# A hybrid RWKV-7 / short-convolution layer stack on one core: the scan in 16 overlapped half steps, the modulation sums on TensorE

## The chip, the cores and the metric

One core of one Trainium2 chip. The metric is the device time of one execution in microseconds, the median of the runs. The profile is one execution taken by the hardware profiler.

## What is computed

Two layers over 256 context tokens and 256 latent tokens of width 1024. Each layer forms modulation columns from `c` and `c_ctx`, projects the modulated input to 3456 columns, runs the RWKV-7 time mixing in both directions (8 heads of 64) and a short convolution, projects back, normalises, and runs a feed-forward (dense in layer 0, top 2 of 8 experts in layer 1).

```python
def step(s, inp):
    w_t, k_t, v_t, kk_t, b_t = inp[:5]
    sa = jnp.einsum("bhvk,bhk->bhv", s, -kk_t)
    s = s * w_t[:, :, None, :] + sa[..., None] * b_t[:, :, None, :] + v_t[..., None] * k_t[:, :, None, :]
    y = jnp.einsum("bhvk,bhk->bhv", s, inp[5]) if readout else None

ml = jnp.split((jax.nn.silu(c) @ w_mod[l] + b_mod[l])[:, None, :], 6, axis=-1)
mc = jnp.split(jax.nn.silu(c_ctx) @ w_mod[l] + b_mod[l], 6, axis=-1)
```

## The kernel before, in words

All activations stay in SBUF with the features on the partitions and the tokens in the free dimension. Five engine programs are written out by hand and meet at semaphores. Each queue runs in order.

Weights come in units of 1 MB through a ring of four slots (`units`, issued by SP in one fixed order, each as soon as the slot's earlier content is declared free). A projection or feed-forward unit is split into a high part by ScalarE (`split_hi`, L302) and a low part by GpSimd (`split_lo`, L308), and TensorE multiplies it as three single-pass products (`three`, L338 to L340). 24 units of the feed-forward and 12 of the first projection have a slab of `w_mod` beside them (128 input rows by 2048 output columns; `beside`, `acc_unit`; two beside each of units 1 to 4 of the projection, one beside units 6 to 13). Forty such slabs make five of the six thirds of the modulation; the first third is multiplied by `mod_first` from whole columns.

Before, VectorE works on a slab (`mod_sums`, L325 and L329): for both streams it multiplies the slab by one column of silu(c) per partition and adds it to `ACC`, two operations of 128x2048. After eight slabs TensorE sums over the partitions (`mod_reduce`, L1643: 16 products of 256 columns, each to a strip of 32 output rows), ScalarE copies the rows out, `mod_turn` (L1652) transposes them, and VectorE's `mod_cols` (L1275, L1282) writes the columns. In the feed-forward, VectorE also multiplies the gates (L1575, L1581), takes the low parts (L1585) and adds the down products to `FACC` (L1561, L1565) out of four banks.

The scan treats 128 tokens a step, 8 steps a layer (4 forward, 4 backward; the context tiles first). In layer 1 the context tiles have no read-out. A step has two halves q of four heads each, with a working set `wk[q]` and four PSUM banks each, and both halves go through every stage together: scores (L1752), masks (VectorE, L1446), transposes (L1761 to L1765), the values' product (L1773), then the inverse of a unit triangular 128x128 matrix for each head, built up from 32x32 blocks. That inverse takes four level rounds: a transpose of T (L1783), 16 squares of 32x32 (L1796), two copies on ScalarE (L1140, L1141), 16 squares (L1815) and an add on VectorE (L1459). A fifth round joins the blocks to 64 (L1788, L1806, L1808, with GpSimd's copies L964), then 64x64 products (L1823, L1831) join them to 128. Then come the solve against 128 columns (L1839), products for the read-out and the state (L1848 to L1889), and VectorE's state update (L1513 to L1517). The next step's exponentials are staged by ScalarE (L1101 to L1103) and VectorE (L1423 to L1427).

An fp32 product appears as two matmul instructions, a transpose as one.

Of the kernel before, what the change touches and what calls it, by code (L numbers as in the profile page):

```python
# [14 lines left out]
def hybrid_kernel(nc, x, c, ctx, c_ctx, w_mod, b_mod, w_in, rk_w0, rk_w2, rk_a0, rk_a2, rk_kk, rk_ka, rk_rk, rk_g2,  # L15
# [9 lines left out]
    P = 128  # L25
# [7 lines left out]
    HS = 64  # L33
# [17 lines left out]
    with es:  # L51
# [27 lines left out]
        cs = sb("cs", [P, 2 * KD + 62])  # L79
        one = 2 * KD + 30  # L80
# [76 lines left out]
        BS = area(o_stage + 1536, NP, P)  # L157
        KS = area(o_stage + 2048, NP, P)
        MI = area(o_stage + 3584, NH, HS)
        AR = area(o + 23040, 2, NP, 2, P)  # L160
        MC = area(o + 23040 + 2048, NP, HS)
        mt = area(o_mix + 1536, NP, HS)
        wk = []
        for q in range(2):
            b = o_ring + q * 6144
            wk.append({
                "S1": area(b, 2, 2, 2, P), "S2": area(b + 1024, 2, 2, 2, P),
                "XA": area(b + 2048, 4, P), "UW": area(b + 2560, 4, P), "TF": area(b + 3072, 4, P),
                "TW": area(b + 3584, 4, HS), "X6": area(b + 3840, 4, HS),
                "LM": area(b + 4096, 5, 4, 32), "YW": area(b + 4096, 4, P),  # L170
                "LC": area(b + 4736, 4, 32), "T": area(b + 4864, 4, 32), "TB": area(b + 4992, 4, 32),
                "XS": area(b + 5120, 4, 32), "X5": area(b + 5248, 2, 32),
                "BT": area(b + 5312, 2, P), "KT": area(b + 5568, 2, P), "GT": area(b + 5824, 2, P)})
# [48 lines left out]
        def acc_unit(m, k):  # L222

            l, part = m // 3, m % 3
            index["acc", m, k] = len(units)
            w = w_mod[l][P * k:P * (k + 1), 2 * D * part:2 * D * (part + 1)]
            units.append((w.rearrange("(k p) n -> p k n", p=P), 1, 2 * D,
                          (("mod_acc", acc_count(m, k)),)))

        def acc_count(m, k):  # L230

            return (KD + 1) * (m - 1) + k + 2
# [77 lines left out]
        ACC = area(o_mix, 2, 2 * D)  # L310

        reduce_at = {4: 3, 8: 4, 12: 5}

        def mod_sums(dve, key):

            for m, k in beside.get(key, ()):
                if k == 0:

                    if m == 1:
                        dve.wait_ge(sem("xT"), KD)  # L320
                    if m == 3:
                        dve.wait_ge(sem("mix_lo"), KD)
                    if m > 1:
                        wait(dve, "mod_mm", 7 + m)
                    nc.vector.memset(ACC[:], 0.0).then_inc(sem("mod_acc"), 1)  # L325
                wait(dve, "mod_acc", acc_count(m, k) - 1)
                wait_unit(dve, ("acc", m, k))
# [45 lines left out]
        for l_ in range(L):  # L373
            for st_ in range(8):
                ybefore[l_, st_] = yn
                yn += reads_out(l_, st_)
            YTOT.append(2 * yn)

# [484 lines left out]
        def _(sp):  # L863
            for i, (src, nk, nm, _) in enumerate(units):
# [3 lines left out]
                for l in range(L):  # L868
                    if i == index[("out", l, 0)]:
                        sp.wait_ge(sem("y_done"), YTOT[l])  # L870
                        sp.wait_ge(sem("state_done"), 16 * (l + 1))
# [9 lines left out]
        def _(pool):  # L881
# [18 lines left out]
            link(nc.gpsimd.memset(cs[:], 0.0))  # L900
            nc.gpsimd.memset(cs[:, one:one + 1], 1.0).then_inc(sem("consts"), 1)
# [22 lines left out]
            for l in range(L):  # L924
                for u in range((NCT + 1) // 2):
                    split_lo(pool, split_of["in", l, u])
                wait(pool, "mod_mm", (8 + 2, 8 + 5)[l])

# [13 lines left out]
                for q in range(2):  # L942
                    nc.gpsimd.memset(wk[q]["GT"], 0.0).then_inc(sem("zeroed"), 1)

                for st in range(8):
                    d, cn = st // 4, 8 * l + st
                    for q in range(2):
                        w, n = wk[q], 2 * cn + q + 1
                        if st % 4 == 0:
                            wait(pool, "pe_uw", n - 2)  # L950
                            nc.gpsimd.memset(w["TF"], 0.0)
                            nc.gpsimd.memset(w["TW"], 0.0).then_inc(sem("zeroed"), 1)
                        pool.wait_ge(sem("act_lc"), n)
                        wait(pool, "pe_y", 2 * ybefore[l, st] + q - 1)
                        link(nc.gpsimd.tensor_tensor(w["LM"], w["LC"][:, None].to_broadcast([P, 5, 4, 32]),  # L955
                                                     level_c[:, d, :, None].to_broadcast([P, 5, 4, 32]), ALU.mult))
                        nc.gpsimd.tensor_tensor(w["LM"][:, 0], w["LM"][:, 0],
                                                ident_c[:, None].to_broadcast([P, 4, 32]), ALU.add) \
                            .then_inc(sem("pool_lm"), 1)
                    for q in range(2):  # L960
                        w, n = wk[q], 2 * cn + q + 1
                        pool.wait_ge(sem("dve_t"), (6 * cn + 4) * 2 + q + 1)
                        f, g = pairs32(d)[0]
                        link(nc.gpsimd.tensor_copy(w["TW"][blk(f), :, 32 * (f % 2):32 * (f % 2) + 32], w["T"][blk(f)]))  # L964
                        nc.gpsimd.tensor_copy(w["TW"][blk(g), :, 32 * (g % 2):32 * (g % 2) + 32], w["T"][blk(g)])                             .then_inc(sem("pool_lm"), 1)
                        pool.wait_ge(sem("pool_lm"), 4 * cn + 2 + q + 1)
# [19 lines left out]
        def _(act):  # L986
# [27 lines left out]
            def mod_rows(m):  # L1014
                wait(act, "mod_mm", 8 + m)
                wait(act, "mod_T", m)
                act.activation(mrow[:], bank[6][:], ACT.Copy).then_inc(sem("mod_rows"), 1)
# [21 lines left out]
            for l in range(L):  # L1039
# [30 lines left out]
                act.wait_ge(sem("zeroed"), 7 * l + 1)  # L1070
# [33 lines left out]

                act.wait_ge(sem("q_done"), l + 1)
                stage(8 * l, 0)
                for st in range(8):
                    d, cn = st // 4, 8 * l + st
                    src, dst = halves(d)
                    for q in range(2):  # L1110
                        w, n, b = wk[q], 2 * cn + q + 1, 4 * q
                        wait(act, "pe_s1", n)
                        lc = w["LC"].rearrange("s (p h) t -> s p h t", h=2)
                        for i in range(4):
                            diag = ps[blk(i), b:b + 2, :].rearrange("s h (p c) -> s p h c", p=2)[:, :, :, blk(i)]
                            ins = act.activation(lc[blk(i)], diag, ACT.Copy)  # L1116
                        ins.then_inc(sem("act_lc"), 1)
                    for q in range(2):
                        w, b = wk[q], 4 * q
                        n = 2 * cn + q + 1  # L1120
# [874 lines left out]
```

## Time and profile before

| | us |
|---|---|
| median of 3 runs | 3100.59 (3099.98 to 3100.67) |
| the profiled execution | 3106.15 |
| its span, first to last instruction | 3104.4 |
| mean granted TensorE clock | 0.897 |
| TensorE busy | 2693.6 |
| VectorE busy | 2035.0 |
| ScalarE busy | 1437.0 |
| GpSimd busy | 1463.6 |

A clock of 1.00 is 2.4 GHz and one of 0.50 is 1.2 GHz; these are the two levels, and a value between is a mean over time. Busy times of different engines overlap, so they do not add up to the span. Idle time of an engine costs something only where it lies on the chain of waits that sets the end.

### The profile page before, as it was taken

Reading aid. Unit: us, or ns where it says so; the run is one execution under the profiler, and the core shown is the slowest. Engines: PE = TensorE matmul, PEld = TensorE weight load, DVE = VectorE, ACT = ScalarE, POOL = GpSimd, SP = SyncE. Lnnn points to the kernel's source line nnn. Section 1 sums busy time; section 2 is a strip of 40 time slices with the busy share of each in tenths; the row PEclk is TensorE's granted clock in tenths of the full one; section 3 lists DMA queues with packets and bytes.
Section 4 is the critical chain, followed back from the end, with each engine's and each line's share of the span. In section 5 each row is a group of like instructions: output and inputs, shape, how many; then the busy total and the mean of one; then the engine's idle time right before and its main releaser. Section 6 shows DMA issues by size and latency. Waiting matters only on the chain.

```text
span 3104.4 us, 56153 instructions
## 1 busy us (share of the span) xinstructions
PE 2693.6 (87%) x22507; PEld 2153.6 (69%) x22507; DVE 2035.0 (66%) x2196; ACT 1437.0 (46%) x1971; POOL 1463.6 (47%) x698
## 2 busy tenths in 40 slices
PE   5895878878988989879678877999999999999998
PEld 3683766645777767667466666878778787787876
DVE  3987334454948483434643436888888888888886
ACT  2232333333221222144434334777767677676775
POOL 3343011122434343324411132877868778687785
PEclk9997667779999999989677688999999999999999
DMA  6530000021433343211000015999989999899994
GB/s 219 177 141 11 3 3 2 3 76 61 176 109 140 118 149 114 90 55 55 5 3 3 3 56 196 366 324 348 339 322 365 324 350 339 324 362 323 349 344 151
DMA packets 255372, 535.10 MB, mean 172 GB/s; under 512 B 9664, under 2 KB 83664, under 8 KB 250064
## 3 DMA queue, kind: packets, MB, share of 16 engines
q1 hardware_dynamic: 252048, 528.51, 48.0%
q10 hardware_dynamic: 3136, 3.85, 0.4%
q8 instruction: 146, 2.39, 0.3%
q14 instruction: 42, 0.34, 0.0%
HBM read 531.28 MB, written 1.05 MB: 171 GB/s over the span
## 4 chain that ended last, share of the span: by engine, by line
PE 46%; POOL 21%; issue 15%; DVE 14%; ACT 4%; DMA 1%; ACTq 0%; POOLq 0%; DVEq 0%; SPq 0%
POOL unit_lo L487 20%; PE bank L338 9%; PE bank L340 9%; PE bank L339 9%; DVE arena L329 4%; PE bank L1839 2%; PE bank L1783 2%; DVE arena L1446 2%; PE bank L1796 1%; PE bank L1752 1%; PE bank L1773 1%; PE bank L1815 1%; PE bank L1823 1%; PE bank L1856 1%; POOL w_lo L308 1%
## 5 line engine op out<-in xcount | busy, mean ns | idle before, releaser
L487 POOL TENSOR_TENSOR unit_lo<-arena,unit_hi 128x512 fp32r<-128x512 f32 x378 | 910.7, 2430 | 298.2 <-ACT unit_hi L475 298.0
L487 DVE TENSOR_TENSOR unit_lo<-arena,unit_hi 128x1536 fp32r<-128x1536 f32 x378 | 814.0, 2165 | 168.8 <-ACT unit_hi L475 168.4
L475 ACT ACTIVATE unit_hi<-arena 128x2048 fp32r<-128x2048 f32 x378 | 723.8, 1918 | 271.1 <-PE bank L340 271.1
L308 POOL TENSOR_TENSOR w_lo<-arena,w_hi 128x2048 fp32r<-128x2048 f32 x78 | 383.1, 4912 | 618.6 <-ACT w_hi L302 618.6
L338 PE MATMUL bank<-h_hi,w_hi 128*128 128x512 f32 (+1 forms) x1008 | 387.4, 384 | 53.7 <-DVE h_lo L1287 41.3
L338 PE MATMUL bank<-unit_hi,x_hi 128*128 128x512 f32 x1008 | 399.1, 396 | 13.6 <-POOL unit_lo L487 7.1
L340 PE MATMUL bank<-unit_hi,x_lo 128*128 128x512 f32 x1008 | 394.3, 391 | 0.0
L339 PE MATMUL bank<-unit_lo,x_hi 128*128 128x512 f32 x1008 | 393.3, 390 | 0.0
L340 PE MATMUL bank<-h_hi,w_lo 128*128 128x512 f32 (+1 forms) x1008 | 377.1, 374 | 0.0
L339 PE MATMUL bank<-h_lo,w_hi 128*128 128x512 f32 (+1 forms) x1008 | 374.8, 372 | 0.0
L329 DVE SCALAR_TENSOR_TENSOR arena<-arena,cs 128x2048 f32<-128x2048 f32 x80 | 299.1, 3779 | 7.8 <-DMA arena<-in_w_mod_dram 7.4
L302 ACT ACTIVATE w_hi<-arena 128x2048 fp32r<-128x2048 f32 x78 | 147.1, 1887 | 255.1 <-PE bank L340 230.0
L338 PEld LDWEIGHTS bank<-h_hi,w_hi 128*128 128x128 f32 x1008 | 193.7, 192 | 100.7 <-issue 42.3
L338 PEld LDWEIGHTS bank<-unit_hi,x_hi 128*128 128x128 f32 x1008 | 189.2, 188 | 69.2 <-issue 16.5
L340 PEld LDWEIGHTS bank<-unit_hi,x_lo 128*128 128x128 f32 x1008 | 189.3, 188 | 41.2
L340 PEld LDWEIGHTS bank<-h_hi,w_lo 128*128 128x128 f32 x1008 | 192.7, 191 | 36.0
L339 PEld LDWEIGHTS bank<-h_lo,w_hi 128*128 128x128 f32 x1008 | 193.8, 192 | 34.2 <-issue 1.9
L339 PEld LDWEIGHTS bank<-unit_lo,x_hi 128*128 128x128 f32 x1008 | 189.5, 188 | 35.4
L338 PE MATMUL bank<-unit_hi,gate_hi 128*128 128x512 f32 x504 | 201.3, 399 | 0.0
L340 PE MATMUL bank<-unit_hi,gate_lo 128*128 128x512 f32 x504 | 197.3, 392 | 0.0
L339 PE MATMUL bank<-unit_lo,gate_hi 128*128 128x512 f32 x504 | 196.8, 390 | 0.0
L955 POOL TENSOR_TENSOR arena<-arena,level_c 128x640 f32<-128x640 f32 x32 | 49.3, 1540 | 248.2 <-ACT arena L1116 188.9
(313 smaller groups left out, 4032.8 us busy)
## 6 DMA issues: line engine op xcount, KB each, us to landing
arena<-in_moe_w_dram SPq DMA_DIRECT2D x378, 1024.0 KB, 5.1
arena<-in_w_mod_dram SPq DMA_DIRECT2D x48, 1024.0 KB, 5.5
arena<-in_ffn_w_dram SPq DMA_DIRECT2D x42, 1024.0 KB, 5.0
arena<-in_w_in_dram SPq DMA_DIRECT2D x26, 1024.0 KB, 5.4
arena<-in_w_out_dram SPq DMA_DIRECT2D x8, 1024.0 KB, 9.3
arena<-in_ctx_dram ACTq DMA_DIRECT2D x1, 1024.0 KB, 11.1
arena<-in_x_dram ACTq DMA_DIRECT2D x1, 1024.0 KB, 13.6
arena<-in_w_in_dram SPq DMA_DIRECT2D x2, 512.0 KB, 3.9
```

The lines of the kernel that those rows point to most:

```text
L302: act.activation(split_views(key)[0], slot_view(key), ACT.Copy).then_inc(sem("w_hi"), 1)
L308: pool.tensor_tensor(lo, slot_view(splits[i][0]), hi, ALU.subtract).then_inc(sem("w_lo"), 1)
L329: ins = nc.vector.scalar_tensor_tensor(out=ACC[:, stream], in0=slot_view(("acc", m, k))[:, 0, :], scalar=cs[:, 2 * k + stream:2 * k + stre ...
L338: nc.tensor.matmul(out_, ah, bh, start=(first and i == 0), stop=False)
L339: nc.tensor.matmul(out_, ah, bl, start=False, stop=False)
L340: ins = nc.tensor.matmul(out_, al, bh, start=False, stop=(last and i == n - 1))
L475: act.activation(moe_split(j)[0], moe_slot(j), ACT.Copy).then_inc(sem("w_hi"), 1)
L487: eng.tensor_tensor(MWL[j % MSPLIT][:, cols], raw, MWH[j % MSPLIT][:, cols], ALU.subtract) \
L955: link(nc.gpsimd.tensor_tensor(w["LM"], w["LC"][:, None].to_broadcast([P, 5, 4, 32]), level_c[:, d, :, None].to_broadcast([P, 5, 4, 32]), ...
L1446: ins = nc.vector.tensor_tensor(w[nm][:, 0:nar, h].rearrange("s a p n -> s p a n"), pk(b + h, 2, 2, P)[:, :, 0:nar], mask, ALU.mult)
L1783: mm_t(bank[b + 2][:, P:2 * P], w["T"].rearrange("s e t -> s (e t)"), ident)
L1839: ins = mm(pk(b, 4, P)[:, i], w["TF"][:, i], w["XA"][:, i], start=True, stop=True)
```

## The change

The modulation: `mod_sums`, `ACC` and `mod_reduce` go. `mod_step` on TensorE multiplies each slab at the end of the unit that it lies beside, four fp32 products of 512 columns, accumulating over eight slabs in bank 6 or 7. The slab's slot is free when these are done. The down products of the feed-forward use three banks (4, 5, 7) instead of four.

The scan: the two halves of a step become two of 16 half steps (`SITEMS`). TensorE's order is written out: the levels of half step i, and between their products the solve, read-out and state of i - 1 (in levels 1 and 2), and the scores, the z sum and the transposes of i + 1 (in levels 3, 4 and 5). ScalarE, VectorE and GpSimd follow the same order. The algebra after the inverse is another: z = inverse x (masked scores x values + a x state), 64 columns a head instead of 128, and the read-out and the new state follow from z directly, without the matrices `XA`, `UW`, `GT`, `YW` and `MI`. `MC` becomes a block-diagonal matrix of 128x128 for each pair of heads. `BK` and `AR` have two buffers, and GpSimd instead of VectorE stages them from the second step on. T is transposed to other columns of the same bank. The number and form of the 32x32 squares in a level stay the same.

```diff
-        reduce_at = {4: 3, 8: 4, 12: 5}
-        def mod_sums(dve, key):
...
-                for stream in range(2):
-                    ins = nc.vector.scalar_tensor_tensor(out=ACC[:, stream], in0=slot_view(("acc", m, k))[:, 0, :],
-                                                         scalar=cs[:, 2 * k + stream:2 * k + stream + 1],
-                                                         in1=ACC[:, stream], op0=ALU.mult, op1=ALU.add)
-                ins.then_inc(sem("mod_acc"), 1)
+        turn_at = {4: 3, 8: 4, 12: 5}
+        mod_bank = (6, 6, 7, 6, 6, 6)
+        turn_bank = (7, 6, 7, 6, 6, 6)
...
+                def stage(st):
+                    d, tj, cn = st // 4, TILE(st), 8 * l + st
+                    tok = slice(tj * P, (tj + 1) * P)
+                    pool.wait_ge(sem("ex"), cn + 1)
+                    wait(pool, "pe_tk", 2 * (cn - 1))
+                    nc.gpsimd.tensor_tensor(BK[:, st % 2, 0], BV[:, d, :, tok], EX[:, 1], ALU.mult)
+                    nc.gpsimd.tensor_tensor(BK[:, st % 2, 1], KDIR[:, d, :, tok], EX[:, 1], ALU.mult)
+                    if st >= 2 and reads_out(l, st - 2):
+                        pool.wait_ge(sem("pe_y"), reads(l, 2 * st - 3))
+                    ins = nc.gpsimd.tensor_tensor(AR[:, st % 2, :, 0], KKN[:, :, tok], EX[:, 2], ALU.mult)
+                    if reads_out(l, st):
+                        ins = nc.gpsimd.tensor_tensor(AR[:, st % 2, :, 1], R[:, :, tok], EX[:, 0], ALU.mult)
+                    ins.then_inc(sem("staged"), 1)
+                zero_t(0)
+                masked_levels(0)
+                for i in range(SITEMS):
+                    if i == 0 or i in (7, 8):
+                        zero_t(i + 1)
+                    if i % 2 == 0 and i // 2 < 7:
+                        stage(i // 2 + 1)
+                    if i + 1 < SITEMS:
+                        masked_levels(i + 1)
+                    half(i)
...
+                stage(8 * l + 1, 1)
+                corner(0)
+                z_in(0)
+                turned_bk(0)
+                for i in range(SITEMS):
+                    level_x(i, 1)
+                    if i:
+                        z_out(i - 1)
+                    level_x(i, 2)
+                    if i % 2 and i // 2 < 6:
+                        stage(8 * l + i // 2 + 2, i // 2 + 2)
+                    level_x(i, 3)
+                    if i + 1 < SITEMS:
+                        corner(i + 1)
+                    level_x(i, 4)
+                    if i + 1 < SITEMS:
+                        z_in(i + 1)
+                    level_x(i, 5)
+                    if i + 1 < SITEMS:
+                        turned_bk(i + 1)
+                    join32(i)
+                    level_x6(i)
+                z_out(SITEMS - 1)
...
+                first_t(0)
+                for i in range(SITEMS):
+                    if i:
+                        join64(i - 1)
+                    level_t(i, 1)
+                    level_t(i, 2)
+                    if i:
+                        read_out(i - 1)
+                        state(i - 1)
+                    if i >= 8 and i % 2 == 0:
+                        bonus(i // 2 - 4)
+                    level_t(i, 3)
+                    if i + 1 < SITEMS:
+                        masks(i + 1, "S2")
+                    level_t(i, 4)
+                    if i + 1 < SITEMS:
+                        masks(i + 1, "S1")
+                    full_t(i)
+                    if i + 1 < SITEMS:
+                        first_t(i + 1)
+                join64(SITEMS - 1)
+                read_out(SITEMS - 1)
...
+            def mod_step(key):
+                for m, k in beside.get(key, ()):
+                    wait_unit(pe, ("acc", m, k))
+                    if k == 0:
+                        wait(pe, "mod_rows", m)
+                        pe.wait_ge(sem("mod_cols"), (1, 1, 1, 2, 4, 5)[m])
+                    wv = slot_view(("acc", m, k))[:, 0, :].rearrange("p (h q n) -> p q h n", h=2, q=4)
+                    for q in range(4):
+                        ins = mm(bank[mod_bank[m]][32 * q:32 * q + 32, :], cs[:, 2 * k:2 * k + 32], wv[:, q],
+                                 start=(k == 0), stop=(k == KD - 1))
+                    ins.then_inc(sem("mod_mm"), 1)
...
+                    for e in range(4):
+                        p, h = e // 2, e % 2
+                        ins = mm(zi[:, p, 64 * h:64 * h + 64], w["S2"][:, 0, h, p],
+                                 VTK[:, TILE(st), 2 * q + p, 64 * h:64 * h + 64], start=(e == 0),
+                                 stop=(st % 4 == 0), skip_group_check=True)
+                    if st % 4:
+                        for p in range(2):
+                            ins = mm(zi[:, p], AR[:, st % 2, 2 * q + p, 0], MC[:, 2 * q + p], start=False, stop=True,
+                                     skip_group_check=True)
+                    ins.then_inc(sem("pe_ax"), 1)
...
+                    for e in range(4):
+                        p, h = e // 2, e % 2
+                        ins = mm(pk(4 * q, 8, HS)[:, e], w["TF"][:, e], w["ZI"][:, p, 64 * h:64 * h + 64],
+                                 start=True, stop=True)
+                    ins.then_inc(sem("pe_z"), 1)
...
+                    w, y_ = wk[q], pk(4 * q + 1, 2, P)
+                    if st % 4:
+                        for p in range(2):
+                            mm(y_[:, p], MC[:, 2 * q + p], AR[:, st % 2, 2 * q + p, 1], start=(p == 0), stop=False,
                                skip_group_check=True)
+                    for p in range(2):
+                        for h in range(2):
+                            mm(y_[64 * h:64 * h + 64, p], VTK[:, TILE(st), 2 * q + p, 64 * h:64 * h + 64],
+                               w["S2"][:, 1, h, p], start=(st % 4 == 0 and p == 0), stop=False, skip_group_check=True)
...
+                    pe.wait_ge(sem("act_z"), SITEMS * l + i + 1)
+                    if not reads_out(l, st):
+                        return
+                    for p in range(2):
+                        for h in range(2):
+                            ins = mm(y_[64 * h:64 * h + 64, p], w["ZS"][:, p, 64 * h:64 * h + 64], w["S1"][:, 1, h, p],
                                      start=False, stop=True, skip_group_check=True)
+                    ins.then_inc(sem("pe_y"), 1)
...
+                    w, m_ = wk[q], pk(4 * q + 2, 2, P)
+                    for p in range(2):
+                        mm(m_[:, p], w["BKT"][:, 2 + p], VTK[:, TILE(st), 2 * q + p], start=(p == 0), stop=False,
+                           skip_group_check=True)
+                    for p in range(2):
+                        ins = mm(m_[:, p], w["BKT"][:, p], w["ZS"][:, p], start=False, stop=True, skip_group_check=True)
+                    ins.then_inc(sem("pe_m"), 1)
...
+                scores(0)
+                z_sum(0)
+                turn_bk(0)
+                for i in range(SITEMS):
+                    level_x(i, 1)
+                    if i:
+                        solve(i - 1)
+                    level_u(i, 1)
+                    if i:
+                        read_values(i - 1)
+                    level_x(i, 2)
+                    if i:
+                        read_z(i - 1)
+                        state(i - 1)
+                    level_u(i, 2)
+                    level_x(i, 3)
+                    if i + 1 < SITEMS:
+                        scores(i + 1)
+                    level_u(i, 3)
+                    level_x(i, 4)
+                    if i + 1 < SITEMS:
+                        z_sum(i + 1)
+                    level_u(i, 4)
+                    level_x5(i)
+                    if i + 1 < SITEMS:
+                        turn_bk(i + 1)
+                    join32(i)
+                    level_x6(i)
+                    join64(i)
+                solve(SITEMS - 1)
+                read_values(SITEMS - 1)
+                read_z(SITEMS - 1)
...
-                            if g + 1 in reduce_at:
-                                pe.wait_ge(sem("mod_cols"), reduce_at[g + 1] + 1)
                             for m in range(KD):
-                                wait(pe, "ffn_acc", KD * g + m - 3)
+                                wait(pe, "ffn_acc", KD * g + m - 2)
                                 col = slice(m * P, (m + 1) * P)
-                                three(bank[4 + m % 4][:], [((wh[:, i, col], wl[:, i, col]),
+                                three(bank[(4, 5, 7)[(KD * g + m) % 3]][:], [((wh[:, i, col], wl[:, i, col]),
                                                             (GH[(2 * g + i) % 4], GL[(2 * g + i) % 4]))
                                                            for i in range(2)]).then_inc(sem("ffn_y"), 1)
+                            mod_step(key)
```

## Rows read from the trace of the kernel before

**Rows 1.** Busy time by stage: stretch, length; PE, PEld, DVE, ACT, POOL busy; clock; DMA.
```profile
62.70:241.80 179.10, 163.62 (x724) 128.11 (x724) 150.85 (x78) 47.36 (x53) 61.96 (x12) 0.95 0.41 143
...
298.20:648.30 350.10, 285.53 (x6512) 236.86 (x6513) 143.07 (x368) 134.13 (x502) 42.91 (x70) 0.71 0.01 3
...
759.00:1302.00 543.00, 491.52 (x2123) 395.00 (x2124) 352.40 (x280) 116.58 (x107) 208.51 (x41) 0.95 0.36 125
...
1508.90:1815.80 306.90, 248.49 (x6320) 204.25 (x6321) 120.88 (x341) 127.03 (x486) 42.95 (x70) 0.72 0.01 3
```

**Rows 2.** Groups by line, 759 to 1302 us: count, busy, mean ns, idle before.
```profile
L338 PE MATMUL bank<-g_hi,w_hi 128*128 128x512 f32 x224 | 96.1, 429 | 49.4 <-DVE arena L1565 34.3 <-DVE arena L1561 6.3 <-DVE mc L1282 5.7
...
L1643 PE MATMUL bank<-arena,cs 128*32 128x256 f32 x96 | 5.9, 384 | 0.0
...
L329 DVE SCALAR_TENSOR_TENSOR arena<-arena,cs 128x2048 f32<-128x2048 f32 x48 | 204.1, 4292 | 0.1
```

**Rows 3.** Waits of PE, 62 to 242 us: total us, times, longest.
```profile
PE bank L1643 <- DVE arena L329: 8.9, 1, 8.9
PE bank L338 <- POOL w_lo L308: 5.2, 1, 5.2
```

**Rows 4.** Timeline of DVE in a down unit without sums ahead: start, us.
```profile
1254.67 0.69 DVE L1565 TENSOR_TENSOR arena<-arena,bank 128x512 f32<-128x512 f32 x1 [0.67 <-PE bank L340]
1256.03 0.69 DVE L1565 TENSOR_TENSOR arena<-arena,bank 128x512 f32<-128x512 f32 x1 [0.67 <-PE bank L340]
```

**Rows 5.** Timeline of PE at the end of the first projection.
```profile
239.46 0.40 PE L340 MATMUL bank<-h_hi,w_lo 128*128 128x512 f32 x1
239.79 1.97 PE L1643 MATMUL bank<-arena,cs 128*32 128x256 f32 x32
```

**Rows 6.** The chain of waits through one scan step, 386 to 432 us.
```profile
386.65 2.81 PE bank L1752 x24
...
395.96 3.31 PE bank L1773 x16
...
408.08 1.11 issue
...
413.56 0.40 PE bank L1783
...
418.37 1.58 PE bank L1831 x15
419.95 3.71 PE bank L1839 x16
...
426.32 1.09 PE bank L1856 x8
```

**Rows 7.** Busy time in stretches of that step and of the feed-forward.
```profile
393.60:424.30 30.70, 25.85 (x686) 20.62 (x684) 8.95 (x26) 12.36 (x47) 1.13 (x4) 0.50 0.01 3
424.30:431.50 7.20, 7.00 (x98) 6.23 (x98) 3.56 (x10) 2.49 (x8) 0.00 (x0) 0.99 0.00 0
817.00:823.80 6.80, 3.62 (x9) 2.85 (x10) 5.57 (x6) 0.00 (x0) 0.38 (x1) 0.50 0.79 289
```

**Rows 8.** Timeline of one level round, one half.
```profile
401.72 0.47 PE L1783 MATMUL bank<-keep,arena 128*128 128x128 f32 x1
...
402.13 0.41 PE L1796 MATMUL bank<-arena 32*32 32x32 f32 x32
...
402.76 0.28 ACT L1140 ACTIVATE arena<-bank 128x128 f32<-128x128 f32 x1
...
402.92 0.29 ACT L1141 ACTIVATE arena<-bank 128x128 f32<-128x128 f32 x1
403.26 0.50 PE L1815 MATMUL bank<-arena 32*32 32x32 f32 x32
...
403.86 0.29 DVE L1459 TENSOR_TENSOR arena<-arena,bank 128x128 f32<-128x128 f32 x1 [1.60 <-PE bank L1815]
```

More of the change, by code:

```diff
@@ L377, in hybrid_kernel, with reads @@
             YTOT.append(2 * yn)
+        SITEMS = 16
+        updates, un = {}, 0
+        for l_ in range(L):
+            for st_ in range(8):
+                for q_ in range(2):
+                    un += st_ % 4 != 3
+                    updates[l_, st_, q_] = un
+        UTOT = [updates[l_, 7, 1] for l_ in range(L)]
+        def reads(l, i):
+            return 2 * ybefore[l, i // 2] + i % 2 + 1
         def CTOK(l, ct):
@@ L1330, in _ @@
                 s0 = split_of[("in", l, 0)]
-                for u in range(2):
-                    mod_sums(dve, ("in", l, u))
                 for ct in range(NCT):
@@ new lines, in bonus @@
+                def bonus(j):
+                    rtok = LTOK(l)
+                    wait(dve, "staged", 8 * l + 4)
+                    link(nc.vector.tensor_tensor(RTB[:, j, rtok], KDIR[:, 0, j, rtok], KDIR[:, 1, j, rtok], ALU.add))
+                    nc.vector.scalar_tensor_tensor(out=RTB[:, j, rtok], in0=R[:, j, rtok], scalar=pcol(l, "rk", j),
+                                                   in1=RTB[:, j, rtok], op0=ALU.mult, op1=ALU.mult) \
+                      .then_inc(sem("bonus_in"), 1)
@@ L1634, in mod_first @@
                     ins.then_inc(sem("mod_mm"), 1)
-            def mod_reduce(m):
-                wait(pe, "mod_acc", acc_count(m, KD - 1))
-                wait(pe, "mod_rows", m)
-                for u in range(8):
-                    q, half = u % 4, u // 4
-                    for s in range(2):
-                        ins = mm(bank[6][32 * q:32 * q + 32, 256 * half:256 * half + 256], cs[:, one - s:one - s + 32],
-                                 ACC[:, s, 256 * u:256 * (u + 1)], start=(s == 0), stop=(s == 1))
-                ins.then_inc(sem("mod_mm"), 1)
+            def mod_step(key):
[9 more added lines that the diff above has]
+                    ins.then_inc(sem("mod_mm"), 1)
             def mod_turn(m):
@@ new lines, in level_x @@
+                def level_x(i, k):
+                    w, b, n = wk[i % 2], 4 * (i % 2), SITEMS * l + i + 1
+                    turn_t(i, k)
+                    pe.wait_ge(sem("pool_lm"), n)
+                    for r in range(4):
+                        for t in range(4):
+                            e = (t + r) % 4
+                            ins = mm(ps[blk(e), b + t, part(0)], w["LM"][blk(t), k, e], w["T"][blk(t), e],
+                                     start=True, stop=True)
+                    ins.then_inc(sem("pe_x"), 1)
@@ new lines, in join64 @@
+                def join64(i):
+                    w, b, n = wk[i % 2], 4 * (i % 2), SITEMS * l + i + 1
+                    src, dst = halves(i // 8)
+                    pe.wait_ge(sem("act_xs"), 6 * n)
+                    pe.wait_ge(sem("dve_t"), 6 * n)
+                    for e in range(4):
+                        ins = mm(pk(b + 3, 8, HS)[src, 4 + e], w["X6"][dst, e], w["TF"][dst, e, dst],
+                                 start=True, stop=True)
+                    ins.then_inc(sem("pe_u"), 1)
```

684 lines of the change are left out of this document (257 added, 427 removed).

## The prediction

> **What bounds the kernel now.** I read the table by stage first [rows 1]. The expert layer after 1815.8 us is not touched by the change, so it is left out. The stages that are touched are the first input projection (179 us), the dense feed-forward of layer 0 (543 us) and the two scans (350 and 307 us). In the projection and the feed-forward TensorE is busy for over 90% of the time at a granted clock of 0.95, with VectorE beside it at 151 and 352 us. In the scans TensorE is busy for 81% at a clock of only 0.71. Then the groups of the feed-forward [rows 2]: the products on g_hi stand still for 49.4 us, put down to VectorE's L1565, L1561 and L1282. VectorE owes that time to 48 sums of L329 at 4.3 us each, which stand ahead of those lines in its queue. So the feed-forward is TensorE's at its unhindered pace, plus stalls that VectorE causes. In the projection the waits name the same cause: 8.9 us for L329 and 5.2 us for a split on GpSimd [rows 3]. Last comes the chain of waits through one scan step, 386.65 to 431.5 us [rows 6]. It passes through every stage one after the other: scores, masks, four level rounds, joins, the solve, the read-out and the state. Nothing of the next step lies beside it. From the scores to the end of L1773, ahead of the first level, 12.6 us pass. From 393.6 to 424.3 us, which holds the levels, TensorE has 1.2 GHz, and after the solid block of solve products (L1839) it has 2.4 GHz [rows 7].
>
> **Part 1, the modulation.** Forty weight slabs are now multiplied on TensorE, four products of 512 columns each, one for each strip of 32 output rows, instead of two VectorE passes each. Price: the nearest row is the reduction L1643, 16 products of 256 columns on the same strips in 1.97 us [rows 5], so 4096 columns; a slab streams 2048 columns: 1.0 us. From the other side, if the strips did not overlap: one fp32 product of 128 columns takes 0.27 us at 2.4 GHz (L1856, four in 1.09 us [rows 6]), and 16 times that is 4.4 us a slab. I take 1.0, because the L1643 row is the same shape.
>
> Feed-forward: 42 units of 48 products. Unhindered, VectorE takes one bank of six products every 1.36 us [rows 4], that is 0.227 us a product and 457 us for 2016. Of the 543 us, 49.4 are the stalls and 5.9 the three reductions [rows 2], and 31 are left: some 6 for the start and the turns, up to 25 for the slow clock after a stall (I take 20), as in 817 to 823.8 us [rows 7], where TensorE is busy for 3.6 of 6.8 us at 1.2 GHz. Gone: 49.4 + 20 + 5.9. Added: 24 slabs x 1.0, and I keep 2 for late slabs. Net -49. The third accumulator bank fewer costs nothing: VectorE needs 0.69 us a bank [rows 4], and three banks of 1.36 us give it 4.1 us for the three operations of that length that it still has from the w3 unit. A slab's slot now comes free when TensorE reaches the end of its unit, not early by VectorE. That moves the loads behind it to that point: two of 1 MB at 289 GB/s [rows 7] are 7.3 us, against two units or 22 us until the split is needed: hidden.
>
> Projection: gone are 8.9 + 5.2 us of waits [rows 3], about 4 us of slow clock (0.95 on average [rows 1]), and the two reductions (3.9). Added: 16 x 1.0, and, as units 1 to 4 carry two slabs, their splits come about a microsecond late, 3 in all. Net -3. After it VectorE's convolution no longer waits for the last reduction: -1. Part 1: -53.
>
> **Part 2, the scan.** Each step's two halves were interleaved. Now 16 half steps run one after the other, each with the rest of its neighbours' work put into its waits. One level of one half, at 1.2 GHz [rows 8]: turn 401.72, squares 402.13, two copies from 402.76 to 403.21, second squares 403.26, add 403.86 to 404.15, so the next turn at 404.20: 2.5 us, of which TensorE stands 0.8 us for ScalarE and 0.6 for VectorE. Interleaved, a round took 3.7 to 4.0 us for both. So the bare levels get longer by 4 x 0.6 us a half step; what is put in the gaps must pay for it.
>
> Put in, at 1.2 GHz, by [rows 6]: solve, 4 products of L1773's kind, 1.7 us; values, 2 of L1839's kind and 4 half-size ones at half of its 0.46, 1.9; read-out (4 half-size) and state (4 full), 2.9; scores 3.7 (1.9 at 2.4 GHz); z sum 2.6. Beyond their gaps: 0.9 + 1.4 + 2.1 + 2.9 + 1.8 = 9.0. The joins: 413.56 to half of L1831 at 419.16, 5.6 us; the masks and transposes on VectorE, which is busy for 41% of the scan [rows 1], lie beside them. So 4 x 2.5 + 9.0 + 5.6 = 24.5, less 0.9 on average for first and last tiles: **23.6 us at 1.2 GHz**. At 2.4 GHz, dense work at 0.59 of that (0.27 to 0.46 us a product [rows 6]): 9.1 + 3.6 + 4.6 - 0.5 = **16.7**. Without read-out (half of layer 1): 19.6 and 14.7. Before, a half step took 21.9 (350.1 / 16).
>
> The clock is the unknown. In before it is low in the levels, high after solid 128-wide work. Now solid work (state, scores, z sum) stands between levels 2 and 4 of every half step, and little in joins and level 1. I take half and half, 20.1, and 18.9 without read-out, where there is less solid work. Layer 0: 16 x 20.1 + 3 for both ends = 325, -25. Layer 1: 8 x 20.1 + 8 x 18.9 + 3 = 315, +8. Part 2: -17, with ends -133 (all at 2.4 GHz) and +73 (all at 1.2 GHz). GpSimd takes over the staging, four products of 128x512 a step: it has 43 us of work in 350 [rows 1], and what it stages is needed a half step later, so even 10 us a step are hidden. ScalarE's copies drop in number. Memsets and copies before the scan go, some four a layer at 0.3 to 0.4 us (L1459's 0.29 [rows 8] is the nearest): -3 in all.
>
> A switch from 128-row work to strips costs little here: L1643 starts 0.33 us after the L340 before it, where such products follow at 0.23, so 0.1 us [rows 5]. The Trainium skill (TensorEngine Tiling, Key Properties) says that a change of tiling mode drains TensorE. By that rule each block put between squares pays twice, 12 switches a half step x 0.1 us x 32 = 38 us more, an estimate, and the sum would be 3065. The level's price in [rows 8] has such switches in it already, unseen, so I leave them out.
>
> **Sum.** 3104.4 - 53 - 17 - 3 = 3031 us of span; the profiled execution's 3106.15 is 5.6 above the median of the runs, 3100.59, so the median is 3.8 below the span: 3027.
>
> **Rivals.** *High clock:* the solid work in every half step keeps 2.4 GHz throughout. 3104.4 - 56 - 133 - 3.8 = 2912. For: the step's last 7.2 us, mixed small products, stayed at 0.99 [rows 7]. Against: the levels always fell to 1.2. The Trainium skill (TensorE: Matmul & The Clock Gate, What's actually happening) says that activity releases the throttle; by that rule the denser mix would rather be here.
> *Low clock, the other side:* the blocks are too short, and TensorE stays at 1.2 GHz in both scans. 3104.4 - 56 + 73 - 3.8 = 3118, slower. It decides once a half step averages over (657 + 56 - 6) / 32 = 22.1 us. For: 3.3 us of L1773 from 395.96 did not raise the clock. Against: L1839 did [rows 6, 7].
> *Strips do not overlap:* 40 x 3.4 = 136 more, 3163. Against: [rows 5].
> *Issue gaps:* rounds in before lose up to 1.1 us to issue, once in a round of some 130 small products [rows 6]. A half step has about 385 products: if the gaps stay, 3 x 1.1 x 32 = 105 more, 3133. Against: 128 products now take over 6 us instead of 4, so the supply has time.
> That the change does not do what it says I rule out: the queues' order is written out and the added waits all point to work that lies earlier.
>
> **Numbers.** Forecast 0.67 (its own range 2960 to 3085, from the bounds of the clock share and the 38 us), high clock 0.12, low clock 0.10, strips 0.03, gaps 0.05, anything else 0.03. 0.2%, 6 us, is about what a measurement of this kernel can tell from no change. Faster 0.67 + 0.12 = 0.79; within it 0.05 (a fifth of low clock, and the rest); slower 0.16. The range takes in most of high clock and the space towards no change: 2925 to 3100.
>
> **What would show it.** Right: feed-forward stage about 494 us with no wait on L1565 over 1 us; TensorE's slab products in blocks of about 1 us; VectorE's 299 us of L329 gone; half steps of 19 to 21 us with the clock changing within each; issue gaps rare. Wrong: a slab block of 3 us; a scan clock at 0.5 or near 1.0 throughout; half steps over 22 us; waits on w_lo in the projection over 2 us each.

## The result, and the profile after

The changed kernel takes 3163.16 us (median of 4 runs, 3156.2 to 3164.9), the kernel before 3100.63 us on the same chip. The ratio is 1.0197, with a 95% interval from 1.0179 to 1.0214: slower by some 62 us, where 73 us less were forecast. The profiled execution took 3164.9 us, its span is 3163.1.

Two lines of the page of after, busy tenths and granted clock in 40 slices of 79 us:

```profile
PE   5995788777899999796778777999999999999998
...
PEclk9996666669999999897565558999999999999999
```

The clock stays low in two places, slices 4 to 9 and 20 to 24. Those are the two scans; slices 17 and 19, at 0.8 and 0.7, lie between the feed-forward and layer 1's scan, where TensorE also waits. The table by stage (length; busy time of PE, PEld, DVE, ACT and POOL; granted clock; DMA share, GB/s) answers to [rows 1]:

```profile
62.70:240.80 178.10, 173.06 (x788) 125.86 (x788) 40.09 (x47) 47.70 (x54) 54.70 (x13) 0.99 0.42 144
294.20:688.50 394.30, 311.00 (x6096) 238.86 (x6096) 108.96 (x288) 104.55 (x373) 78.49 (x98) 0.61 0.01 2
799.00:1297.00 498.00, 495.04 (x2223) 382.59 (x2224) 147.31 (x237) 118.35 (x108) 189.52 (x42) 1.00 0.40 138
1499.00:1875.00 376.00, 299.67 (x5960) 233.20 (x5960) 95.85 (x284) 105.90 (x377) 75.60 (x98) 0.55 0.01 3
```

The feed-forward went from 543 to 498 us at a clock of 1.00. Layer 0's scan went from 350.1 to 394.3, layer 1's from 306.9 to 376.0 (373.6 from its first score to the first product behind it). The first part of the change gained about what it was forecast to gain; the second lost 111 us (657.0 us for both scans before, 767.9 now).

Groups of the changed feed-forward by line, and the waits of TensorE in the changed projection, against [rows 2, 3]:

```profile
L313 PE MATMUL bank<-g_hi,w_hi 128*128 128x512 f32 x224 | 88.2, 394 | 0.0
...
L1648 PE MATMUL bank<-arena,cs 128*32 128x512 f32 x192 | 25.6, 605 | 0.0
```

```profile
PE bank L313 <- DVE h_lo L1292: 12.6, 4, 11.4
PE bank L313 <- POOL w_lo L303: 2.6, 2, 1.6
```

The 49.4 us ahead of the g_hi products are 0.0, and 24 slabs (192 records) cost 25.6 us, 1.07 each.

Now one half step of the changed scan, as the chain of waits has it (start us, us, what). Only VectorE, ScalarE and issue pieces between products are time in which TensorE stands:

```profile
367.55 0.40 PE bank L1775
367.96 0.34 PE bank L1784 x24
368.30 1.90 PE bank L1845 x8
370.20 0.34 PE bank L1794 x25
370.54 1.15 PE bank L1856 x4
371.69 1.05 PE bank L1860 x8
372.74 0.41 PE bank L1775
373.15 0.34 PE bank L1784 x25
373.49 1.05 PE bank L1871 x8
374.54 1.15 PE bank L1881 x4
375.70 0.85 PE bank L1884 x4
376.55 0.51 PE bank L1794 x25
...
377.08 0.29 DVE arena L1436
377.37 0.33 DVE arena L1461
377.70 0.19 DVE arena L1475
...
378.52 0.30 DVE arena L1479
...
378.96 2.00 PE bank L1739 x16
...
382.22 0.69 DVE arena L1421
...
382.96 1.12 PE bank L1752 x8
...
386.38 0.69 DVE arena L1421
...
387.12 1.13 PE bank L1766 x4
...
389.77 1.13 PE bank L1826 x8
...
391.36 1.11 PE bank L1836 x8
```

Read it in three blocks. From 367.55 to 377.06 the solve (L1845), the values, read-out and state products lie between the squares without a gap. Then come three stands that my sum did not have: for the state update (L1475, L1479) ahead of the scores L1739, for a mask (L1421) ahead of the z sum L1752, and for the other mask ahead of the turns L1766. The last block is the joins. The busy time of the same pieces, with the clock:

```profile
367.55:372.74 5.19, 5.19 (x87) 4.17 (x86) 0.71 (x2) 0.83 (x3) 0.00 (x0) 0.50 0.00 0
372.74:377.06 4.32, 4.15 (x82) 3.17 (x81) 0.00 (x0) 2.00 (x5) 0.00 (x0) 0.50 0.02 4
377.06:378.96 1.90, 0.60 (x34) 0.40 (x34) 1.67 (x6) 0.45 (x2) 0.00 (x0) 0.99 0.00 0
378.96:380.96 2.00, 2.00 (x31) 1.67 (x35) 0.00 (x0) 0.80 (x3) 0.00 (x0) 1.00 0.04 8
380.96:382.96 2.00, 0.87 (x66) 0.53 (x66) 1.49 (x3) 0.68 (x3) 1.54 (x1) 1.00 0.00 0
382.96:385.05 2.09, 2.09 (x23) 1.86 (x30) 0.00 (x0) 0.04 (x1) 0.46 (x1) 0.73 0.00 0
385.05:387.12 2.07, 1.10 (x50) 0.61 (x49) 1.54 (x4) 0.71 (x4) 0.99 (x3) 0.50 0.00 0
387.12:392.47 5.35, 3.66 (x45) 2.89 (x45) 1.38 (x5) 1.90 (x6) 2.06 (x2) 0.50 0.02 3
```

The 9.5 us of solid work ran at 1.2 GHz throughout, and 2.4 GHz came when it was over. It stayed for some 7 us, of which 2.4 are stands for VectorE; only the scores used it whole. So in this half step the boost falls into the waits. It is no exception: layer 0's scan has 86 us at 2.4 GHz, in which TensorE is busy for 56 (65%), and 308 us at 1.2 GHz, in which it is busy for 255 (83%). In layer 1's scan TensorE is busy for 65% of the 35 us at 2.4 GHz, too.

### The profile page after: what moved, and what is told of

It is laid out like the page before. It is cut to its first block, busy times and chain, and to the rows that moved or that the text cites. A ratio compares the mean times of both kernels' runs of the same rounds, so it can differ in the third digit from the quotient of the medians.

```text
span 3163.1 us, 54432 instructions
## 1 busy us (share of the span) xinstructions
PE 2780.0 (88%) x21883; PEld 2167.2 (69%) x21883; DVE 1652.5 (52%) x1964; ACT 1384.9 (44%) x1731; POOL 1501.8 (47%) x746
## 4 chain that ended last, share of the span: by engine, by line
PE 53%; POOL 21%; issue 12%; DVE 9%; ACT 3%; DMA 1%; ACTq 0%; POOLq 0%; DVEq 0%; SPq 0%
POOL unit_lo L476 19%; PE bank L313 10%; PE bank L315 10%; PE bank L314 10%; PE bank L1739 3%; PE bank L1845 2%; PE bank L1794 2%; PE bank L1752 1%; DVE arena L1421 1%; PE bank L1775 1%; PE bank L1648 1%; PE bank L1826 1%; PE bank L1836 1%; PE bank L1766 1%; POOL w_lo L303 1%
## 5 line engine op out<-in xcount | busy, mean ns | idle before, releaser
L303 POOL TENSOR_TENSOR w_lo<-arena,w_hi 128x2048 fp32r<-128x2048 f32 x78 | 354.7, 4548 | 593.3 <-ACT w_hi L297 593.3
L1436 DVE TENSOR_TENSOR arena<-arena,bank 128x128 f32<-128x128 f32 x128 | 36.8, 288 | 416.9 <-PE bank L1794 416.9
```

What stands on the lines that cost most here:

```text
L303: pool.tensor_tensor(lo, slot_view(splits[i][0]), hi, ALU.subtract).then_inc(sem("w_lo"), 1)
L1436: nc.vector.tensor_tensor(w["T"], w["T"], ps[:, b:b + 4, part(4)], ALU.add).then_inc(sem("dve_t"), 1)
```

## Experiments

The runs below were taken on three chips, where the kernel before takes 3097.8, 3100.9 and 3101.0 us; each ratio is against the kernel before on the same chip, and a difference between two runs on different chips can be off by some 3 us.

**One part alone.** Two kernels, each with one half of the diff: the modulation (cs, mod_step, three accumulator banks, no VectorE sums), and the scan (half steps, z form, staging on GpSimd).

> The new modulation with the scan of before. If the two parts add up, the gain of the modulation seen in the changed kernel's stages stands alone: feed-forward 543 to 498 us (-45), scan start -4, second projection -5, so about 3047 to 3055 us. If part of that gain comes from the new scan's buffers or staging, the time stays above 3070.

Measured: 3052.65 us, ratio 0.9842 (0.9821 to 0.9862).

> The new scan with the modulation of before. If the parts add up: 3100.6 + 44 + 69 = 3214 us (3205 to 3220), with the scans at 394 and 376 us. If the new scan is slow because the new modulation runs beside or ahead of it (slab loads, a throttle spent earlier), it comes out under 3180.

Measured: 3217.84 us, ratio 1.0384 (1.0366 to 1.0403). The parts add up within 7 us: 48 us less and 117 more make 69, the whole change cost 62. In the profiled executions they add up exactly: the spans are 53.6 us shorter and 112.1 longer than before, 58.5 together, and that of the whole change is 58.7 longer. The scan of the second has the same clocks and lengths as in the changed kernel (393.8 us at 0.61 and 373.9 at 0.55), so the modulation has nothing to do with its pace. What follows is about the scan alone.

**Filling products.** Twelve products a half step whose result nobody reads, in the places where TensorE stands, in a bank of the other half that is free then (shortened: the guards `if i + 1 < SITEMS` are left out here and in the next edit):

```diff
+def fill(i, count):
+    for _ in range(count):
+        mm(bank[7 - 4 * (i % 2)][:, 256:384], ident, ident, start=True, stop=True)
 level_x(i, 3)
+fill(i, 4)
 scores(i + 1)
 ...
 level_x5(i)
+fill(i, 3)
 turn_bk(i + 1)
 join32(i)
+fill(i, 4)
 level_x6(i)
+fill(i, 1)
 join64(i)
```

> The changed kernel with twelve dense 128x128x128 products a half step (4 ahead of the scores, 3 ahead of the turns of B and K, 4 ahead of the last 64-row join's first product, 1 ahead of its second), whose result nobody reads, put where TensorE stands and waits. Theory clock (the half step is long because the granted clock falls in the waits): clock in the scans from 0.6 to over 0.9, half step from 24.6 to 18 to 20 us, total 2980 to 3030. Theory waits (the chain through VectorE and ScalarE sets the pace and the clock adds little): clock may rise, time falls by less than 30 us. If the clock doesn't rise, the fillers cost 12 x 0.46 = 5.5 us against 4.6 us of standing: 3190 to 3220.

Measured: 3061.16 us, ratio 0.9899 (0.9861 to 0.9936), that is 102 us less than without them, though 384 useless products were added. The four runs spread from 3047.4 to 3081.1 us. The scans of the fastest, which is the profiled one, by the busy table:

```profile
293.90:631.60 337.70, 295.38 (x6480) 236.38 (x6480) 109.57 (x288) 104.54 (x373) 78.47 (x98) 0.87 0.01 3
1442.60:1756.80 314.20, 270.95 (x6336) 218.35 (x6336) 95.47 (x280) 104.43 (x373) 74.16 (x95) 0.88 0.01 3
```

The two scans took 652 us and not 768, at a clock of 0.87 and 0.88. The real work and its order are the same; what changed is the clock and what stands in the waits. The theory that VectorE's and ScalarE's waits alone set the pace (under 30 us less) falls; the time itself stayed 30 us above what the clock theory gave, with half steps of 20.4 us on average (652 / 32) and single ones up to 23, where 18 to 20 were expected.

**The same with narrow products.** `ident[:, 0:32]` as the stationary operand in place of `ident`.

> Control for the twelve filling products a half step: same places, same number, same 128 rows and 128 streamed columns, but only 32 stationary columns, a quarter of the array. If it is the time in which TensorE streams that holds the clock, this comes out as with the full ones, 3050 to 3080. If it is how much of the array works, the clock stays near 0.6 and the fillers cost up to 1 us a half step: 3160 to 3220.

Measured: 3062.41 us, ratio 0.9886 (0.9854 to 0.9918), scans at 0.87 and 0.86: the same as with the full ones within the intervals. The second case of the expectation falls for this kernel; more than that these places and sizes don't tell.

**The next half step's work one gap later.** Scores in level 4, z sum behind the 32-row join, turns of B and K behind the last join's first product; ScalarE's and VectorE's orders follow:

```diff
 level_x(i, 3)
-scores(i + 1)
 level_u(i, 3)
 level_x(i, 4)
-z_sum(i + 1)
+scores(i + 1)
 level_u(i, 4)
 level_x5(i)
-turn_bk(i + 1)
 join32(i)
+z_sum(i + 1)
 level_x6(i)
+turn_bk(i + 1)
 join64(i)
```

> The changed kernel with the next half step's work one gap later: scores in level 4 and not 3, the z sum after the 32-row join, the turns of B and K ahead of the 64-row join. It takes away the three stalls on VectorE (state update ahead of the scores, mask ahead of the z sum, mask ahead of the turns), about 1 us each beyond my sum, for a bare level 3. Theory waits: half step 1 to 2 us shorter, 3100 to 3130. Theory clock: the same work in other places leaves the clock as low or lower: 3155 or above.

Measured: 3168.44 us, ratio 1.0228 (1.0210 to 1.0247), no gain. This reads like the clock theory, but a large part of it was my edit: on VectorE I had put the four copies of full T ahead of the two masks. The waits of TensorE in layer 0's scan show what that cost ahead of the z sum (total us, times, longest):

```profile
PE bank L1751 <- DVE arena L1421: 18.2, 16, 1.4
```

In the changed kernel the z sum waited 9.5 us for its mask there. The order was put right, masks ahead of the copies, and run without fillers:

> The later gaps and the two masks ahead of the copies of T on VectorE, as in the run with six fillers, but without any filler. Theory clock: without fillers the clock stays near 0.58 in the scans and the waits that are gone are worth about what they are at 1.2 GHz, some 0.5 to 1 us a half step: 3130 to 3150, and the six fillers are what brought the rest down to 3064. If the order did it, this is within 20 us of 3064.

Measured: 3123.32 us, ratio 1.0073 (1.0055 to 1.0091), 40 us less than the changed kernel. The busy table of its scans:

```profile
293.70:663.20 369.50, 312.98 (x6096) 239.62 (x6096) 108.92 (x288) 104.71 (x373) 78.61 (x98) 0.62 0.01 2
1472.30:1829.30 357.00, 299.34 (x5953) 233.70 (x5953) 94.81 (x280) 104.68 (x373) 74.34 (x95) 0.55 0.01 2
```

The clock is that of the changed kernel (0.61 and 0.55), the scans are 41 us shorter. The swap of masks and copies alone is worth 46 us in the scans (772.9 to 726.5). Of these, 28.6 are the z sum's wait (30.8 us in both layers, 2.2 left); the rest is busy time, and its cause is open. In layer 0's scan the changed kernel had the waits below; the new order has 1.4 us left of the three on VectorE, and 1.0 of the first, on ScalarE ahead of the last join:

```profile
PE bank L1826 <- ACT arena L1153: 19.3, 16, 1.2
PE bank L1752 <- DVE arena L1421: 9.5, 16, 1.4
PE bank L1739 <- DVE arena L1479: 8.8, 12, 0.9
...
PE bank L1766 <- DVE arena L1421: 7.1, 15, 0.7
```

The three on VectorE are 25.4 us there and 13.6 in layer 1, 39 in all, of which 37 go. But the new order moves other waits too: TensorE's waits for ScalarE ahead of the joins fall by 51 us over both scans (53.6 to 3.0), because the blocks now lie there, those inside the levels and ahead of the first join rise by 39 (6.6 to 45.6), where nothing lies in between now, and those for VectorE's add by 3.5. Together this makes 45 us less of waiting, for 41 us of scan. So 40 us is what the new order gains as a whole; VectorE's three stands are the largest part of the balance, not all of it.

**Both together.** The later gaps, masks ahead of the copies, with fillers: six a half step, then ten (and four more where there is no read-out), then fifteen (and six).

> The kernel with the later gaps, its two masks ahead of the copies of T on VectorE, and six full filling products a half step (2 and 1 in the bare level 3, 2 ahead of the last join's first product, 1 behind the turns). Theory clock alone: clock over 0.85, time as with twelve fillers, about 3050 to 3060. If the VectorE waits count once the clock is held, it is under 3020, as three stalls of about 1 us are gone from 32 half steps. If six are too few, the clock stays under 0.75 and it is over 3120.

Measured: 3063.84 us, ratio 0.9867 (0.9818 to 0.9917), clocks 0.76 and 0.66. It is none of the three cases: six fillers are too few to hold the clock, and where it held, a half step was faster than any seen. One such half step, and the whole scans of the run with ten:

```profile
404.93:422.05 17.12, 15.30 (x398) 12.16 (x398) 6.78 (x19) 7.41 (x25) 5.05 (x6) 1.00 0.01 4
```

> The later gaps with ten fillers a half step in place of six, and four more where a half step has no read-out. With six, half steps at 2.4 GHz take 17.1 us and those that lost the clock 20 to 25 us, mean 20.2. Theory clock: with more fillers nearly all half steps keep it, 18 us on average, 32 x 2.2 = 70 us less: 2980 to 3010. If a filler only costs its own 0.27 us, 3080 or above.

```profile
294.30:600.20 305.90, 274.97 (x6424) 220.37 (x6424) 109.45 (x288) 104.56 (x373) 78.48 (x98) 0.91 0.01 3
1411.60:1708.30 296.70, 269.28 (x6345) 220.81 (x6345) 95.43 (x280) 104.45 (x373) 74.18 (x95) 0.89 0.01 3
```

Measured: 3001.13 us, ratio 0.9695 (0.9666 to 0.9725). The two scans take 603 us, against 657 before and 768 in the changed kernel. This is the fastest version, 3% below the kernel before.

> The same with fifteen fillers a half step, and six more without read-out. Clock near 1 throughout the scans, but the five more cost up to 5 x 0.27 = 1.4 us a half step, less what stands in waits (about 0.5): within 15 us of the run with ten if the clock was held there already; clearly faster only if it was not.

Measured: 3028.22 us, ratio 0.9775 (0.9755 to 0.9795), clocks 0.93 and 0.93. The first case holds in its mechanism and not in its size: the five more brought the clock from 0.90 to 0.93, cost their own time, and the sum is 27 us slower, where at most 15 were expected.

**The scan of before with one order changed.** On the new modulation, the four value products and their copies go ahead of the transposes, because VectorE finishes the mask they need first:

```diff
 for q in range(2):
+    pe.wait_ge(sem("dve_s2"), n)
+    ... four products on w["S2"], pe_ax
+for q in range(2):
     pe.wait_ge(sem("dve_s1"), n)
     ... six transposes, pe_tk
-for q in range(2):
-    pe.wait_ge(sem("dve_s2"), n)
-    ... four products on w["S2"], pe_ax
```

> New modulation, scan of before, with one order changed in each step: the four value products and their copies (they need the mask on S2, which VectorE makes first) ahead of the transposes (they need the mask on S1, which it makes last). In the run with the new modulation alone TensorE stands 3.7 us there and then works 5.9 us to the first level. The work that moves into the gap takes 3.3 us at 1.2 GHz: gain 2.4 to 2.8 us a step, 38 to 45 us in all, so 3005 to 3015; if the clock also stays high longer, below 3000. Rival: the first level waits for GpSimd's masked levels and the first T instead, then over 3035.

Measured: 3028.26 us, ratio 0.9766 (0.9750 to 0.9782), 24 us less than with the new modulation alone, not 38 to 45. Then one filler in each level round:

> The same, with one dense 128x128x128 product whose result nobody reads in each of the five level rounds of a step. Theory clock: the levels keep 2.4 GHz, a round falls from 3.1 to about 2.4 us, 16 x 5 x 0.7 = 56 us less than without it: about 2955. If one product a round is too little, the clock stays and each costs 0.46 us: 16 x 5 x 0.4 = 32 us more than without it.

Measured: 3030.26 us, ratio 0.9777 (0.9761 to 0.9794): neither. The clock rose only from 0.73 to 0.75 in layer 0 and from 0.71 to 0.76 in layer 1, and the time stayed the same within 2 us. Part of what is missing from the changed order is in the waits of TensorE, layer 0's scan, of the run without the fillers:

```profile
PE bank L1778 <- issue: 11.6, 12, 1.3
PE bank L1759 <- issue: 9.6, 11, 1.4
...
PE bank L1746 <- issue: 4.3, 7, 0.6
...
PE bank L1769 <- issue: 1.1, 2, 0.7
```

L1759 and L1778 are the squares. In this scan TensorE stands for 26.6 us in these four groups while no engine is named; the kernel before has 23.1 in its four largest. Over both scans the balance comes out: against the new modulation alone the waits for VectorE's masks fall from 42.7 to 10.0 us, those with no engine named rise from 51.8 to 58.6, and 26 us are left, where the scans are 24 shorter. So the changed order filled the gap for 33 us, less than 38 to 45, and 7 came back elsewhere. For the fillers the reason is open. The layer 0 scan of the changed kernel has one such wait of 0.7 us. What lies behind these waits was not tried.

## Why the prediction was wrong

**Modulation (-53 forecast).** Right. The run with it alone is 48 us faster than 3100.6 by the medians and 53.6 by the spans of the profiled executions, and the rows agree term by term: 1.07 us a slab against 1.0, waits on g_hi 49.4 to 0.0, VectorE's 299 us of sums gone, the feed-forward at 498 against 494. In the projection the 8.9 us for L329 are gone, and of the 5.2 us for w_lo 2.6 remain (the 12.6 us for h_lo are as before); the scan starts at 294.2 against 298.2. Part of the agreement is luck: the feed-forward gained 45 and not 49, and 4.6 us that the sum did not have came between the feed-forward and layer 1's scan (206.9 to 202.3).

**Scan (-17 forecast, +111 measured).** Wrong, and the range too. Three steps failed.

The first is the choice "half and half" of the clock. I took a share of one half at 2.4 GHz, because solid blocks stood between levels 2 and 4. The clocks of 0.61 and 0.55 are shares of 0.22 and 0.10 (clock less 0.5, twice). With these shares, my own two bounds give 16 x (23.6 - 0.22 x 6.9) = 353 for layer 0 and 16 x (21.6 - 0.10 x 5.9) = 336 for layer 1, 695 with the 6 us for the ends, in place of 640. So 55 of the 128 us that I missed are the clock by the sum's own prices. What I overlooked is in the table of the half step: the solid block itself got 1.2 GHz. The boost came behind the block, where my sum had no work but TensorE had waits. Why it comes only there stays open. The fillers show that this can be turned: 102 us from filling alone, 122 us (3123.32 to 3001.13) with the later gaps.

The second is the sentence that masks and transposes on VectorE "lie beside" the joins, and the level price that took the gap of a level for free room. A block put in a gap needs its own inputs there. The scores wait for the state update, the z sum for one mask, the turns for the other, and all three are VectorE's, queued behind the add of the level. That is 39 us of waits over both scans. The run that removes 37 of them has scans 41 us shorter, though there other waits moved as well.

The third is the sentence that leaves the change of tile form out ("so I leave them out"), and with it the price of the products, which came out too low by some 1.0 us a half step with read-out: solve 1.90 for 1.7, values 2.20 for 1.9, read-out and state 3.05 for 2.9, and, by the two rows below, scores 3.79 for 3.7 and z sum 2.93 for 2.6 at 1.2 GHz.

```profile
1784.44:1787.37 2.93, 2.93 (x23) 2.71 (x30) 0.00 (x0) 0.25 (x2) 0.00 (x0) 0.50 0.00 0
1598.73:1602.52 3.79, 3.79 (x30) 2.82 (x35) 0.00 (x0) 1.32 (x6) 0.49 (x1) 0.51 0.00 0
```

Much of this is paid where a block of full 128x128 products stands between products of another form, as the rows of the half step show. The solve's price was half of L1773's 3.31 us [rows 6], eight records of the same shape, 1.66; L1845's eight, between squares, take 1.90. L1881's four records, behind L1871's 64-column tiles, take 1.15 us; L1884's four, of the same shape and right behind L1881's, take 0.85; L1856's four behind squares take 1.15 again. All of these ran at 1.2 GHz. So a block between other forms costs 0.2 to 0.3 us more than in a solid run. With six such blocks a half step that is an estimate of 38 to 58 us if all ran at 1.2 GHz, some of it in my prices already, as L1839's row begins with such a change.

Over 32 half steps the 1.0 us is at most 32 us, and 55 + 39 + 32 = 126 comes nearer to the 128 than so rough a sum deserves; its three parts overlap, as the clock scales the third and some of the waits of the second moved rather than went.

**My bounds.** The lower one, 16.7 us at 2.4 GHz, was reached once the three stands were gone and fillers held the clock: 17.12, in the best half step shown. The upper one, 23.6 at 1.2 GHz, was not a bound: half steps of the changed kernel reach 27.6, as from 1820.22 us, all of it at 1.2 GHz:

```profile
1820.22:1847.83 27.61, 22.78 (x385) 17.50 (x385) 7.70 (x21) 5.86 (x22) 2.56 (x4) 0.50 0.01 2
```

The rival *low clock*, which I gave one chance in ten, is nearly what happened (0.61 and 0.55, where it has 0.50); its 3118 was built on that bound, and it decided from 22.1 us a half step where 24.6 and 23.4 came.

**The other rivals.** *High clock* did not come by itself: the scans have 0.61 and 0.55, where before they had 0.71 and 0.72. The Trainium skill says that activity releases the throttle (TensorE: Matmul & The Clock Gate, What's actually happening). The fillers agree with that (0.87 and 0.88); the denser mix that I expected of the change did not bring it. *Issue gaps* were absent in the changed scan (0.7 us), and are a price of the interleaved levels of before instead. *Strips do not overlap*: refuted by the 1.07 us a slab; that its 3163 is also the measured time is chance. The change of tile form was no rival but a cost that I left out, and it is there: 0.2 to 0.3 us a block, as above. The Trainium skill says that a change of tiling mode drains TensorE (TensorEngine Tiling, Key Properties). The trace agrees that such a change costs time, and the 38 us that I worked out beside that rule are of the right size.

## What to carry to other kernels

Where TensorE's granted clock changes within a stage, put the clock beside the chain of waits before counting on it: a higher clock that arrives in a wait is lost. When dense work is put into another chain's gaps, check for each block which engine makes its last input and what that engine has queued ahead of it; moving three blocks one gap later, with the masks first in VectorE's queue, gave 40 us here, and with the masks last it gave nothing. Price a small block by a row that stands between products of another tile form, not by a row from a solid run. And if TensorE must wait anyway, cheap products with no reader can be worth more than they cost (ten a half step gave 122 us), but the number must be found by runs: six are 63 us slower than ten here, and fifteen 27.

## What the runs showed of the hardware

The granted clock was 1.2 GHz for all of a solid block of 9.5 us and 2.4 GHz in the 7 us behind it, in which TensorE stood for 2.4 us (367.55 to 384 us of the changed kernel). Fillers with 32 stationary columns did as much as with 128 (3062.41 and 3061.16 us). At 1.2 GHz the records of the solve (128x128 tiles) start 0.21 us apart, and 0.35 us lie between the start of its last and that of the first square of 32x32 behind it (369.78 and 370.13 us of the changed kernel). The new scan with fillers spreads more from run to run than without: by 34 us with twelve and with six a half step, 19 with ten, 11 with fifteen, against 9 in the changed kernel, and the runs of one kernel are slower by their clock: with twelve fillers 3047.4 us at a mean of 0.942 and 3081.1 us at 0.927. The scan of before with the changed order spreads by 0.8.
